# Modulation chunks summed in place and turned in three batches, heads turned inside the projection tiles, and the first prompt pairs ahead of the last tile's heads, in a two-layer attention, SSD and expert backbone

### What does this kernel compute?

```python
D_MODEL = 1024; SEQ = 128; DEC_SEQ = 512; PAST_LEN = 128; DEPTH = 2
N_HEADS = 16; N_KV_HEADS = 4; HEAD_DIM = 64

def modulation(cond, w, b):                    # w is 1024 x 6144 for each layer
    m = jax.nn.silu(cond) @ w + b
    return jnp.split(m, 6, axis=-1)

def adaln(x, g, shift, scale):
    return rms_norm(x, g) * (1 + scale) + shift

for layer in range(DEPTH):
    sh1p, sc1p, g1p, sh2p, sc2p, g2p = modulation(cond_p, mod_w[layer], mod_b[layer])
    sh1s, sc1s, g1s, sh2s, sc2s, g2s = modulation(cond_s, mod_w[layer], mod_b[layer])
    hp = adaln(xp, norm1_g[layer], sh1p, sc1p)
    hs = adaln(xs, norm1_g[layer], sh1s, sc1s)
    if layer % N_MIXERS == 0:
        yp, kp, vp = attn_context(hp, attn_w_qkv[i], attn_q_norm_g[i], attn_k_norm_g[i], attn_w_o[i])
        ys = attn_latent(hs, cache_k[:, i], cache_v[:, i], attn_w_qkv[i], ...)
    else:
        yp, sp = ssd_mixer(hp, ...)
        ys, _ = ssd_mixer(hs, ...)
    xp = xp + g1p * yp
    xs = xs + g1s * ys
    xp = xp + g2p * moe(adaln(xp, norm2_g[layer], sh2p, sc2p), ...)
    xs = xs + g2s * moe(adaln(xs, norm2_g[layer], sh2s, sc2s), ...)
```

### What does the change do?

- A modulation chunk is now 16 products of 256 columns: the two halves of its 512 columns go to different groups of 32 partitions. The stationary operand is a 32-wide window of a mostly empty tile (`COND`), and the window's place puts each chunk's two rows elsewhere, so that several chunks add up in the same PSUM region. Batch 0 (chunks 0 to 3) and chunks 4 to 7 are accumulated in PSUM; from chunk 8 on DVE adds each chunk to `MS`.
- There is one turn for each batch (0 to 3, 4 to 11, 12 to 23) in place of one for each chunk, and DVE adds the bias once for each batch.
- Chunks 0 and 1 stand ahead of the norm's transposes. Chunks 4 and 5 follow the projection, 6 and 7 lie in prompt steps 5 and 7, and within a step the chunk is now the last piece of PE's work. From chunk 4 on they use the upper half of bank 4.
- The modulation of the input is signalled separately for the prompt tile and for the latent tiles, and each third of the first tile's projection waits only for its own weights.
- The first two thirds of a tile's heads are turned in the middle of the next tile's last third, the last third after it. The heads of the last tile and of the cached keys are turned within attention steps 2 and 4, so that the first prompt pairs come ahead of them.
- The first rows of the modulation are turned and stored once in place of twice, and one load of `w_o` comes after three rounds of chunk loads.

```diff
-        MS = page(22.25, 512)
-        CONDP = page(22, KD * 32).rearrange("p (k c) -> p k c", c=32)
+        MS = page(22.5, 256)
+        COND = page(22, KD * 64).rearrange("p (k c) -> p k c", c=64)
...
-            return 8 + (s - CTX_PAIRS - 1) // 2 if s % 2 == 1 and CTX_PAIRS < s < PAIRS else None
+            return 6 + (s - 5) // 2 if s % 2 == 1 and 5 <= s < PAIRS else None
+
+        def sums_taken(n):
+            return 0 if n < 3 else 1 if n < 7 else n - 5
+
+        BATCHES = [(0, 4), (4, 12), (12, 24)]
+        TURN_AFTER = {2 * (n1 - 6) + 4: b for b, (n0, n1) in enumerate(BATCHES) if n0 > 0}
...
-            load_wo(1)
-
             for r0, rounds, l, b0 in ((0, 3, 0, 6), (3, 6, 1, 0)):
                 with sp.Fori(0, rounds) as i:
                     for m, j in enumerate((0, 2)):
                         sp.wait_ge(s_wused[j], i + (r0 + 2))
                         sp.dma_start(WS[j], wv[l][i * 2 + (b0 + m)]).then_inc(s_w[j], 16)
+                if l == 0:
+                    load_wo(1)
...
-            def mod_chunk(w, n, used):
-
-                pe.wait_ge(s_mcols, n + 1)
+            def mod_chunk(w, n, bank, used):
+
+                b = next(b for b, (n0, n1) in enumerate(BATCHES) if n0 <= n < n1)
+                n0, n1 = BATCHES[b]
+                at, c0 = 30 - 2 * (n - n0), 0 if bank == 7 else 2 * P
+                first, final = (n0, n1 - 1) if b == 0 else (4, 7) if n < 8 else (n, n)
+                if n == first:
+                    pe.wait_ge(s_mcols, b)
+                    pe.wait_ge(s_ms, sums_taken(n - 1))
                 for k in range(KD):
-                    q = 32 * (k % 4)
-                    last = nc.tensor.matmul(ps[q:q + 32, 7, :], CONDP[:, k, :], w[:, k, :], start=(k < 4), stop=(k >= 4))
+                    for half in range(2):
+                        q = 64 * (k % 2) + 32 * half
+                        last = nc.tensor.matmul(ps[q:q + 32, bank, c0:c0 + 2 * P], COND[:, k, at:at + 32],
+                                                w[:, k, 2 * P * half:2 * P * (half + 1)],
+                                                start=(n == first and k < 2), stop=(n == final and k >= KD - 2))
                 last.then_inc(used, 1)
-            def mod_turn():
-
+            def mod_turn(b, bank):
+
+                pe.wait_ge(s_ms, sums_taken(BATCHES[b][1] - 1))
+                w = 2 * (BATCHES[b][1] - BATCHES[b][0])
                 for m in range(4):
-                    last = nc.tensor.matmul(ps[:, 7, 2 * m:2 * m + 2], MS[:, m * P:(m + 1) * P], tab[:, T_SUM:T_END],
-                                            start=True, stop=True)
+                    for r in range(2):
+                        q = 64 * r + 32 * (m // 2)
+                        last = nc.tensor.matmul(ps[:, bank, 2 * P + m * w:2 * P + (m + 1) * w], MS[:, m % 2 * P:(m % 2 + 1) * P],
+                                                ident[:, q:q + w], start=(r == 0), stop=(r == 1))
                 last.then_inc(s_mturn, 1)
             def mod_rows(q0, q1, bank):
@@ -638,63 +656,49 @@
             pe.wait_ge(s_init, 80)
             nc.tensor.transpose(ps[:, 7, 0:P], ROWS0, ident).then_inc(s_condT, 1)
-            norm_transposes(0)
             pe.wait_ge(s_condS, 1)
             for n in range(4):
+                if n == 2:
+                    norm_transposes(0)
                 pe.wait_ge(s_w[n] if n < 3 else s_ex[0], 16)
-                mod_chunk(WS[n] if n < 3 else EX[0], n, s_wused[n] if n < 3 else s_exused[0])
-                pe.wait_ge(s_ms, n + 1)
-                mod_turn()
-
-
-            def turn_heads(t):
+                mod_chunk(WS[n] if n < 3 else EX[0], n, 7, s_wused[n] if n < 3 else s_exused[0])
+            mod_turn(0, 7)
...
+            def turn_heads(t, rounds):
                 src = [QF[:, 0:512], QF[:, 512:1024], KDUP[:, :, :, :].rearrange("p g two d -> p (g two d)")]
                 if t == NT:
                     pe.wait_ge(s_kv, 48)
                     src = [KDC[:, :, :, :].rearrange("p g two d -> p (g two d)")]
                 else:
                     pe.wait_ge(s_qf, t + 1)
-                for r, s in enumerate(src):
+                for r in rounds:
                     m = 3 * t + r
                     if m >= 2:
                         pe.wait_ge(s_tqe, m - 1)
-                    if r == 0 and t in (1, 2):
-                        pe.wait_ge(s_mcols, t + 5)
-                    if r == 0 and t == 3:
-                        pe.wait_ge(s_mrow, 1)
                     for a in range(4):
-                        last = nc.tensor.transpose(ps[:, 6 + m % 2, a * P:(a + 1) * P], s[:, a * P:(a + 1) * P], ident)
+                        last = nc.tensor.transpose(ps[:, 6 + m % 2, a * P:(a + 1) * P], src[r][:, a * P:(a + 1) * P], ident)
                     last.then_inc(s_tq, 1)
-            for j in range(3):
-                pe.wait_ge(s_w[j], 2 * 16)
             pe.wait_ge(s_hT, NT)
-            pe.wait_ge(s_apd, 1)
-            pe.wait_ge(s_apa, 1)
             for t in range(NT):
-                if t >= 2:
+                if t < 2:
+                    pe.wait_ge(s_apd, t + 1)
+                    pe.wait_ge(s_apa, t + 1)
+                else:
                     pe.wait_ge(s_qn, t - 1)
                     pe.wait_ge(s_v, t - 1)
                 for j in range(3):
-                    if j == 2 and t in (2, 3):
-                        pe.wait_ge(s_ex[3 - t], 16 * (t - 1))
-                        pe.wait_ge(s_tqe, 3 * (t - 1))
-                        mod_chunk(EX[3 - t], t + 2, s_exused[3 - t])
-                    if j == 2 and t == 4:
-                        pe.wait_ge(s_tqe, 9)
-                        pe.wait_ge(s_mcols, 7)
-                        mod_rows(0, 1, 7)
+                    if t == 0:
+                        pe.wait_ge(s_w[j], 2 * 16)
                     for k in range(KD):
+                        if t >= 1 and j == 2 and k == 4:
+                            turn_heads(t - 1, (0, 1))
                         last = nc.tensor.matmul(ps[:, 3 * (t % 2) + j, :], HT[:, k, t * P:(t + 1) * P], WS[j][:, k, :],
                                                 start=(k == 0), stop=(k == KD - 1))
                 last.then_inc(s_qkv, 1)
-                if t in (2, 3):
-                    pe.wait_ge(s_ms, t + 3)
-                    mod_turn()
                 if t >= 1:
-                    turn_heads(t - 1)
-            turn_heads(NT - 1)
-            turn_heads(NT)
+                    turn_heads(t - 1, (2,))
...
+                    if s - 1 in TURN_AFTER:
+                        pe.wait_ge(s_mcols, TURN_AFTER[s - 1] + 1)
+                    if mod_number(s - 1) is not None:
+                        pe.wait_ge(s_ms, sums_taken(mod_number(s - 1)))
...
-            def shares(q, after):
+            def shares(q):
                 pe.wait_ge(s_rx, q + 1)
-                if after is not None:
-                    pe.wait_ge(s_mcols, after + 2)
+                if q >= 1:
+                    pe.wait_ge(s_rs, q)
+                if 4 * q + 8 > ROWS_STEP:
+                    pe.wait_ge(s_mrow, 1)
...
+            pe.wait_ge(s_qn, NT - 1)
+            pe.wait_ge(s_v, NT - 1)
+            for n in (4, 5):
+                pe.wait_ge(s_ex[(n + 1) % 2], 16 * (n - 3))
+                mod_chunk(EX[(n + 1) % 2], n, 4, s_exused[(n + 1) % 2])
...
-            pe.wait_ge(s_tqe, 16)
-            for n, j in enumerate((0, 2)):
-                pe.wait_ge(s_w[j], 48)
-                mod_chunk(WS[j], 6 + n, s_wused[j])
-                pe.wait_ge(s_ms, 7 + n)
-                mod_turn()
             for s in range(DRAIN):
                 q, k = divmod(s - 1, 4)
                 q = q - 1
                 units, pieces = parts(s), blocks(q, k)
+                if s == CTX_PAIRS:
+                    pe.wait_ge(s_tqe, 16)
                 if s < PAIRS:
                     scores(s)
                 if "e" in units:
                     turn(s - 1, "e")
                 for j in pieces:
                     values(q, j)
-                if mod_number(s - 1) is not None:
-                    pe.wait_ge(s_ms, mod_number(s - 1) + 1)
-                    mod_turn()
+                if "c" in units:
+                    turn(s - 1, "c")
+                if k == 3 and q >= 0:
+                    shares(q)
+                if "o" in units:
+                    turn(s - 1, "o")
+                if s == 2:
+                    turn_heads(NT - 1, range(3))
+                if s == 4:
+                    turn_heads(NT, range(1))
                 if mod_number(s) is not None:
                     n = mod_number(s)
                     j = (0, 2)[n % 2]
                     pe.wait_ge(s_w[j], n // 2 * 16)
-                    if q >= 1:
-                        pe.wait_ge(s_oev, q)
-                    if s == ROWS_STEP + 1:
-                        pe.wait_ge(s_mrow, 2)
-                    mod_chunk(WS[j], n, s_wused[j])
-                if "c" in units:
```

(193 more changed lines are left out.)

58 lines of the change are left out of this document (7 added, 51 removed).

### What did one profiled run look like?

One profiled execution on the slowest core, in us unless ns is written; L12 is line 12 of the kernel. 1 busy time (PEld: TensorE's weight loads), 2 busy tenths in 40 slices (PEclk: granted clock), 3 DMA queues, 4 the chain that ended last, 5 costly groups with the idle time before them and its releaser, 6 DMA issues.

```text
span 1729.5 us, 17622 instructions
## 1 busy us (share of the span) xinstructions
PE 1465.1 (85%) x6921; PEld 735.1 (43%) x6921; DVE 581.1 (34%) x905; ACT 556.4 (32%) x1220; POOL 182.4 (11%) x171
## 2 busy tenths in 40 slices
PE   4889599999984999848989989999799998499980
PEld 2344344444452333236545545455445445233320
DVE  1122266664432000054355355435543032200004
ACT  3110245443110222144284374474560011021211
POOL 0012200000002000020041121210410100200002
PEclk9899689999986999958999999999899998699995
DMA  9400834548846999950413232232144023699995
GB/s 359 167 1 0 273 122 172 191 151 271 279 138 228 350 377 385 356 194 7 156 61 110 98 102 87 80 122 98 37 163 177 28 82 113 252 342 377 385 331 207
DMA packets 192414, 321.10 MB, mean 186 GB/s; under 512 B 8750, under 2 KB 118782, under 8 KB 192326
## 3 DMA queue, kind: packets, MB, share of 16 engines
q1 hardware_dynamic: 175196, 271.86, 45.9%
q0 software_dynamic: 8528, 31.17, 4.8%
q10 hardware_dynamic: 8608, 16.94, 2.6%
HBM read 278.00 MB, written 41.94 MB: 185 GB/s over the span
## 4 chain that ended last, share of the span: by engine, by line
PE 70%; DVE 8%; issue 7%; DMA 6%; ACT 3%; SPq 3%; POOL 2%; ACTq 0%; POOLq 0%; DVEq 0%
PE ps L844 10%; PE ps L940 9%; PE ps L1096 8%; PE ps L981 7%; PE ps L865 4%; PE ps L811 4%; PE ps L688 3%; PE ps L728 3%; PE ps L942 2%; PE ps L621 2%; PE ps L744 2%; PE ps L708 2%; PE ps L1065 2%; DMA mem<-in_expert_w_up 2%; PE ps L833 1%
## 5 line engine op out<-in xcount | busy, mean ns | idle before, releaser
L844 PE MATMUL ps<-mem 128*32 128x512 f32 (+1 forms) x1408 | 205.2, 611 | 15.2 <-issue 12.1
L940 PE MATMUL ps<-mem 128*128 128x512 f32 x384 | 171.1, 599 | 0.1
L981 PE MATMUL ps<-mem 128*128 128x512 f32 x320 | 140.7, 593 | 0.6 <-ACT mem L1437 0.6
L1728 DVE TENSOR_TENSOR mem<-ps,mem 128x256 f32<-128x256 f32 x28 | 11.9, 425 | 383.9 <-ACT mem L1272 383.9
L1096 PE MATMUL ps<-mem 128*128 128x512 f32 x320 | 138.9, 593 | 0.4 <-DVE mem L1888 0.4
L1798 DVE SCALAR_TENSOR_TENSOR mem<-mem 128x642 f32<-128x642 f32 x96 | 92.6, 965 | 87.5 <-ACT mem L1361 85.0
L844 PEld LDWEIGHTS ps<-mem 128*32 128x32 f32 (+1 forms) x1408 | 62.0, 120 | 139.9 <-issue 139.9
L688 PE MATMUL ps<-mem 128*128 128x512 f32 x240 | 107.0, 605 | 7.8 <-DMA mem<-in_attn_w_qkv 7.8
L865 PE MATMUL ps<-mem 128*32 128x512 f32 (+1 forms) x704 | 102.0, 595 | 12.6 <-ACT mem L1276 8.1
L940 PEld LDWEIGHTS ps<-mem 128*128 128x128 f32 x384 | 72.0, 192 | 82.0 <-issue 81.5
L1397 ACT ACTIVATE mem<-mem,small 128x128 f32<-128x128 f32 x320 | 95.1, 391 | 24.3 <-DMA mem<-cum_rows 24.3
(11 more groups left out here) (299 smaller groups left out, 1974.8 us busy)
## 6 DMA issues: line engine op xcount, KB each, us to landing
mem<-in_mod_w SPq DMA_DIRECT2D x24, 2048.0 KB, 8.0
mem<-in_expert_w_gate SPq DMA_DIRECT2D x40, 1024.0 KB, 12.5
mem<-in_expert_w_up SPq DMA_DIRECT2D x40, 1024.0 KB, 13.3
mem<-in_expert_w_down SPq DMA_DIRECT2D x40, 1024.0 KB, 12.3
mem<-cum_rows SPq DMA_DIRECT2D x40, 512.0 KB, 4.9
mem<-slot_rows SPq DMA_DIRECT2D x28, 512.0 KB, 10.0
slot_rows<-mem ACTq DMA_DIRECT2D x28, 512.0 KB, 6.8
slot_rows<-mem SPq DMA_DIRECT2D x1, 11264.0 KB, 49.7
```

Source lines behind the costliest of these rows:

```text
L844: last = nc.tensor.matmul(ps[c:c + w, 2 + j, :], XGT[j][:, k, c:c + w], GUW[l][m][:, k, :], start=(k == 0), stop=(k == KD - 1))
L940: nc.tensor.matmul(ps[:, b, :], w[:, k, :], HT[:, k, SEQ:TOK], start=(k == 0), stop=(k == KD - 1))
L981: last = nc.tensor.matmul(ps[:, ZBANK[t], :], HT[:, k, t * P:(t + 1) * P], WZ[2 * k // KD][:, k % (KD // 2), :], start=(k == 0), stop=(k = ...
```

### How fast was the old version?

| what | value |
|---|---|
| time, median of 3 runs | 1732.28 us (1729.66 to 1733.89) |
| the profiled execution's own time | 1731.41 us |
| span of its profile | 1729.5 us |
| PE busy | 1465.1 us (85%) |
| DVE / ACT busy | 581.1 us (34%) / 556.4 us (32%) |
| mean granted clock of TensorE | 0.923 |
| chain that ended last | PE 70%, DVE 8%, issue 7%, DMA 6% |
| `mod_chunk` products (L621) | 49.7 us busy, first at 27.6, last at 412.7 us |
| `mod_turn` products (L627), 53.1 to 437 us | 22.39 us busy |
| 215 to 300 us | PE 79.33, DVE 54.81, ACT 41.68 us busy |
| 300 to 418 us | PE 113.34, DVE 72.91, ACT 55.28 us busy |

### Faster or slower?

The edit saved 1.5% of the run time.

The changed kernel takes 1707.29 us (median of 4 runs, 1704.08 to 1708.88), where the kernel before took 1732.61 us: a ratio of 0.9854, 95% interval 0.9835 to 0.9873, or 25 us less.

A forecast was written before the change was run, and what follows sets the result against it. TensorE was taken to set the time from the first projection to the end of attention, the start waiting for transfers. Savings of 9.5, 12, 9 and 10 us, summed as 40 us, gave 1692 us, 8 times in 10 between 1676 and 1709.

The forecast's parts named there:

- The start: Before the projection: the first tile begins behind chunk 3 and the prompt's modulation, about 43.5 us instead of 53.1, 9.5 us less.
- The projection: In the projection: 9.0 us of waits for copied banks and two turns with their gaps go, 12 us less.
- Between projection and latent pairs: There, prompt pairs fill part of 10.5 us spent on last heads and two turns go: 9 us less after moved chunks.
- The latent pairs: In the latent pairs: 16 turns of about 1 us go, two batch turns return, some waits surface: 10 us less.
- The way to a slower kernel: Chunks at issue pace (38 us) plus DVE's sums (16 us): 54 us against 40 saved, 1746 us; slower 0.03.
- DVE's sums in bank 4: Part of the slower case: these sums hold up every second pair by 1 us, 16 us in all.
- The later stages: After the latent pairs: these stages, transfers included, hang on the same last chunks and should shift whole.

### Why was the prediction right about the direction and wrong about the latent pairs?

The main cause of the measured 25 us: TensorE starts the projection earlier, no longer waits for ScalarE within it, and works on prompt pairs while the last tile's heads are made. Waiting again for all weights cost 12 us (ratio 0.9924 against 0.9854), turning the heads behind the tile again 11 us (0.9919), and putting the last heads ahead of the prompt pairs again 9 us (0.9909). Each alone undoes a third to a half of the gain; their sum of 33 us is more than the whole, and the latent pairs give back 12.9 us.

- **The start, said to be 9.5 us less from a first weight piece that lands 11.8 us before the last.** Right: 10.8 us. The first product moved from 53.10 to 42.30 us. It was said to wait last for the prompt's modulation; by the trace it waits last for the first piece's transfer, 3.1 us. With the wait for all three pieces restored it began at 52.66 us.
- **The projection, said to be 12 us less by lost waits for copied banks, and turns.** Right: 13.4 us. Of these, 3.8 are only the products of chunks 4 and 5, which now follow the projection, and 2.9 us of the 9.0 us of waits lay behind its last product, so that the sum as it was meant comes to 12.5. Turning the heads behind the tile again made the projection 11.4 us longer: 8.8 us of waits for ScalarE's copies, and 2.6 us by which products took longer, at a mean granted clock of 0.96 in place of 0.98.
- **Between projection and latent pairs, said to be 9 us less.** The right mechanism, sized at half: 17.1 us. 7.8 of them are the overlap of prompt pairs with the last heads. The other 9.3 are what is left when that is undone: the turns and copies of chunks 6 and 7 are gone, and their products, 3.15 and 3.64 us long before at a mean granted clock of 0.61 in that stretch, take 1.93 us each inside the prompt steps, where the stretch has 0.77. In the trace of that variant, chunks 6 and 7 with their turns and waits, a stretch of 14.9 us before, have left a wait of 2.3 us; the prompt steps that hold their products now take 1.9 us more, and the stretch in front, with chunks 4 and 5 in it, 1.3 us more.
- **The latent pairs, said to be 10 us less since 16 turns of about 1 us go.** This step failed, with the wrong sign: 12.9 us more. It took TensorE for the limit because it was busy 193.25 of 202.57 us, and it put the waits that would surface at about 2 us (16 us of turns less 4 us of batch turns, and 10 us gained). In the steps that had these turns, every other one, the limit was a loop through two engines: TensorE's scores, DVE's row maximum and copies, DVE's copy of the first turned scores, TensorE's next turns in the same bank, and the next scores behind them. Such a step, with cached scores to turn, takes 6.07 us, before and after. The turn of a chunk stood within it while TensorE waited for DVE, so taking it out only uncovered the wait. In the changed kernel TensorE waits 24 times for that copy, 23.4 us in all, where before it waited twice, 1.3 us. Putting about as many small products back between the turns cost nothing (a ratio of 0.9852 against 0.9854); with the chunk also back ahead of the last turn, they made TensorE 12.5 us busier and the stage no longer (206.3 against 207.0 us).
- **What the step did not see at all** is that the change moves the chunk's 1.93 us from inside that loop to behind its last turn, where it is in series. A step that carried a chunk and one block of values grew from 5.57 to 6.49 us. With the chunk alone moved back such steps took 5.59 us, the latent stage fell by 8.5 us, and the kernel took 1696.66 us, a ratio of 0.9807 (0.9759 to 0.9854); as this interval reaches up to the changed kernel's own ratio, the 8.5 us rest on the traces. They are two thirds of the 12.9 us.
- **The remaining 4.4 us** (207.0 against 202.6): with the chunk moved back, the first four latent steps take 23.8 us, before 20.9. In two of them the chunk, which now shares PSUM bank 4 with the cached scores, starts only when DVE has copied these: waits of 2.02 and 0.64 us that the chunk in bank 7 did not have. This is read from the trace and the code; no run leaves that wait out. The step with the first batch turn takes 7.8 us in place of 6.1. These are 4.6 us. The end of the stage, with the second batch turn, takes 1.3 us more, and against it stand two steps of the kernel before that were 1.6 us longer than others of their form, at a granted clock of 0.89.
- **The way to a slower kernel** was said to be 16 products of 256 columns at the pace of issue, doubling a chunk. They do not: a chunk takes 1.93 us against 1.92. The other part, DVE's sums in bank 4 that hold up every second pair by 1 us, did not come either: with the chunk moved back, the step that carries it and one block of values takes 5.59 us with the sum in it, against 5.57 before.
- **The later stages, said to shift whole.** Right within 1.2 us.

The total of 1707 us lay within the range of 1676 to 1709 us, near its upper end, and that is partly luck: two errors cancelled in part (11 us too little gained ahead of the latent pairs, 23 us too much in them).

The Trainium skill, page Perfetto Trace Analysis, section Identifying the Most-Contended Engine, says that the busy share of matmuls is not a good measure of how close a kernel is to roofline, and names the busy share of weight loads, beside the share of peak arithmetic, in its place. The trace agrees as to the first: in the latent pairs products were busy for 95% of the stage and weight loads for 96.67 of 202.57 us, 48%, and the sixteen turns could go without making it shorter.

### What carries over to other kernels?

A busy share of 95% does not say that an engine's work sets the time: find the loop between engines that sets one step, and ask whether the work you take out or move lies inside a wait of that loop or in series with it. Filler work belongs between two instructions that wait on another engine; moved behind the last of them, the same 1.93 us made a step with one block of values 0.9 us longer. A one-time wait can cost more than its length, if the granted clock falls with it: in the projection, 8.8 us of waits cost 11.4. Work that depends on nothing (prompt pairs, the first weight piece, heads of the tile before) is worth placing wherever a long one-time wait stands.

### What did the runs show of the hardware?

Sixteen float32 products of 256 columns, cycling through four groups of 32 output rows, take as long as eight of 512: 1.93 us with 32 records against 1.92 with 16 (the profile has two records for one float32 product). Twice the instructions and weight loads cost nothing that shows at this size. The products of a chunk in the traces of before and of the changed kernel (shortest, median and longest record in ns, then first and last start in us):

```profile
L621 PE MATMUL ps<-mem x384: 589/592/1062, 27.6 to 412.7; 128*32 128x512 f32 x192
```

```profile
L633 PE MATMUL ps<-mem x768: 379/379/636, 18.5 to 386.1; 128*32 128x256 f32 x192
```

One record of 256 columns is 379 ns long, more than half of 592, but the records overlap: one starts about every 60 ns (1.93 us over 32), where those of 512 columns start every 120 ns (1.92 us over 16). The Trainium skill, page TensorEngine Tiling (Array Packing), section Performance Considerations, puts about 60 cycles of overhead on each matmul, so that one column takes as long as 60. At 256 columns nothing of it shows here: the 32 records take 1.93 us, the 16 of 512 columns 1.92.

The granted clock of TensorE was lower around two of three waits of 2.92 us each. With the heads turned behind the tile, they ended at 88.79, 115.54 and 142.29 us, and the granted clock was 0.66 from 88 to 93 us, 0.71 from 114.7 to 119.7 and 1.00 from 141.5 to 146.5. The changed kernel has none of these waits and a granted clock of 1.00 from 60 to 152 us.
